# Compressed keys in one buffer with the local keys, and compressed values padded to 128 rows

## The edit

The compressed keys move behind the 640 local keys in the same buffers, and the score over the last 128 local keys and the 64 compressed keys is one pair of 192 columns. The compressed values get 64 rows of zeros more, and the weights are transposed in full tiles of 128 columns: columns 704 to 767 of `prob` are cleared by GpSimd, behind item 7's transposes and ahead of the table load for items 8 to 15. ORDER is another list; the part around item 8 is shown.

```diff
-S7 MG0:1 Wh E T6 PV5 COk:0 COk:1 CHv:0 CHv:1 X7 L6 K1.0:0 Wh N7 O3 K1.0:1 O5 E PV6
-S8 Wh T7 K1.1:0 X8 L7 K1.1:1 N8 Wl E Wl
-S9 L8 E T8 PV7 K0.0:0 X9 O7 N9 E Wl COv:0
-S10 COv:1 K0.0:1 E Wh X10 T9 PV8 Q1:0 Wl K0.1:0 Wh L9 Wh N10 Wl Wl
...
+S7 Wh E COk:0 T6 PV5 COk:1 CHv:0 X7 L6 CHv:1 N7 Wh O3 O5 K1.0:0 E PV6
+S8 Wh T7 K1.0:1 K1.1:0 X8 L7 K1.1:1 N8 Wl E Wl
+S9 E L8 T8 PV7 K0.0:0 X9 O7 N9 Wl E COv:0
+S10 COv:1 E Wh K0.0:1 T9 X10 PV8 Q1:0 Wl K0.1:0 Wh L9 Wh N10 Wl Wl Wh
...
-            [(f"kwa{g}", [P, WCOLS], r32) for g in range(NG)] + [(f"kwb{g}", [P, WCOLS], r32) for g in range(NG)]
-            + [(f"kca{g}", [P, CP], r32) for g in range(NG)] + [(f"kcb{g}", [P, CP], r32) for g in range(NG)]
-            + [("v_win", [P, NT - WT0, NG, 2 * DH], r32), ("v_cmp", [CP, NG, 2 * DH], r32), ("pos", [P, 2, CMP_STRIDE // 2, 2])],
+            [(f"kwa{g}", [P, WCOLS + CP], r32) for g in range(NG)] + [(f"kwb{g}", [P, WCOLS + CP], r32) for g in range(NG)]
+            + [("v_win", [P, NT - WT0, NG, 2 * DH], r32), ("v_cmp", [P, NG, 2 * DH], r32), ("pos", [P, 2, CMP_STRIDE // 2, 2])],
...
                 pool.dma_start(ident[:, :], ident_in).then_inc(s_ident, 16)
+                nc.gpsimd.memset(v_cmp[CP:P, :, :].bitcast(f32), 0.0).then_inc(s_pad, 1)
...
-                    pool.dma_start(kwb[g][DH:AUG, :], key_pos_in[:, WT0 * P:]).then_inc(s_aug, 16)
-                    pool.dma_start(kcb[g][DH:AUG, :], cmp_pos_in).then_inc(s_aug, 16)
+                    pool.dma_start(kwb[g][DH:AUG, 0:WCOLS], key_pos_in[:, WT0 * P:]).then_inc(s_aug, 16)
+                    pool.dma_start(kwb[g][DH:AUG, WCOLS:WCOLS + CP], cmp_pos_in).then_inc(s_aug, 16)
...
+                pool.wait_ge(s_pad, 1)
+                pool.wait_ge(s_t, NH)
+                nc.gpsimd.memset(prob[:, WCOLS + CP:WCOLS + P], 0.0).then_inc(s_pad, 1)
 
                 pool.wait_ge(s_max, STAT0[NH])
                 pool.dma_start(table[:, 0:WCOLS + CP], tab_wc_in).then_inc(s_tab, 16)
...
-                        parts = [(kwa[g], kwb[g], 0, 0, HALF), (kwa[g], kwb[g], HALF, HALF, WCOLS), (kca[g], kcb[g], 0, WCOLS, WCOLS + CP)]
+                        parts = [(kwa[g], kwb[g], 0, 0, HALF), (kwa[g], kwb[g], HALF, HALF, WCOLS + CP)]
...
                     if item(i)[0] == "wc":
-                        last = nc.tensor.transpose(turned[0:CP, n:n + P], prob[:, n:n + CP], ident[:, :])
+                        if i == NH:
+                            pe.wait_ge(s_pad, 2)
+                        last = nc.tensor.transpose(turned[:, n:n + P], prob[:, n:n + P], ident[:, :])
...
-                        tiles = [(v_win[:, t, h // HPG, :], P) for t in range(NT - WT0)] + [(v_cmp[:, h // HPG, :], CP)]
+                        tiles = [(v_win[:, t, h // HPG, :], P) for t in range(NT - WT0)] + [(v_cmp[:, h // HPG, :], P)]
```

More of the change, by code:

```diff
@@ L123 @@
 ORDER = """
-SQ0 NM0 SQ1 NM1 Wh Wl XT0 SQ2 NM2 XT1 VN7:0 Wh SQ3 Wl SQ4 NM3 NM4 XT2 VN3:0 VN3:1 SQ5 VN7:1 E Wh E NM5 XT3 Wh XT4
-    VN4:0 VN4:1 GW VN5:0 E SQ6 VN5:1 Wl Wl NM6 E XT5 Q0:0 Wh SQ7 Wl NM7 XT6 VN6:0 VN6:1 E Wh Wl XT7 Q0:1 Wh Wl E
-    Kslc.0:0 Kslc.0:1 Kslc.1:0 E QT0 Kslc.1:1 QE0 VT:0 E VT:1 Wh Wh Wl
+SQ0 NM0 SQ1 NM1 Wh Wl XT0 SQ2 NM2 XT1 VN7:0 Wh SQ3 Wl SQ4 NM3 NM4 XT2 VN3:0 VN3:1 SQ5 VN7:1 E Wh E NM5 XT3 Wh XT4 VN4:0 VN4:1
+    GW VN5:0 E SQ6 VN5:1 Wl Wl NM6 E XT5 Q0:0 Wh SQ7 Wl NM7 XT6 VN6:0 VN6:1 E Wh Wl XT7 Q0:1 Wh Wl E Kslc.0:0 Kslc.0:1 Kslc.1:0
+    E QT0 Kslc.1:1 QE0 VT:0 E VT:1 Wh Wh Wl
 S0 E VTT Ck.0:0 Wl X0 N0 VTE Ck.0:1 T0
@@ L130 @@
 S3 T2 CHk:0 CHk:1 Kwin.1:0 Wl X3 L2 Kwin.1:1 N3 E Wl E
-S4 T3 PV2 Cv.0:0 Cv.0:1 L3 X4 N4 O1 PV3 E T4
-S5 Cv.1:0 Wh L4 X5 N5 Wl
-S6 Cv.1:1 Wh Wh Wl X6 T5 MG0:0 PV4 Wl N6 L5 E E
-S7 MG0:1 Wh E T6 PV5 COk:0 COk:1 CHv:0 CHv:1 X7 L6 K1.0:0 Wh N7 O3 K1.0:1 O5 E PV6
-S8 Wh T7 K1.1:0 X8 L7 K1.1:1 N8 Wl E Wl
-S9 L8 E T8 PV7 K0.0:0 X9 O7 N9 E Wl COv:0
-S10 COv:1 K0.0:1 E Wh X10 T9 PV8 Q1:0 Wl K0.1:0 Wh L9 Wh N10 Wl Wl
-S11 Wh X11 E T10 Q1:1 PV9 Wl N11 Wh L10 O9
-S12 K0.1:1 E T11 PV10 V0.0:0 X12 L11 V0.0:1 N12 Wl
@@ L140 @@
[L140 to L147, removed]
+S4 Cv.0:0 T3 PV2 Cv.0:1 X4 L3 N4 O1 PV3 E Wh T4
@@ new lines @@
+S5 Wl X5 N5 L4 Cv.1:0
+S6 Wh Wh Cv.1:1 Wl X6 T5 MG0:0 PV4 Wl L5 N6 E MG0:1 E
+S7 Wh E COk:0 T6 PV5 COk:1 CHv:0 X7 L6 CHv:1 N7 Wh O3 O5 K1.0:0 E PV6
+S8 Wh T7 K1.0:1 K1.1:0 X8 L7 K1.1:1 N8 Wl E Wl
+S9 E L8 T8 PV7 K0.0:0 X9 O7 N9 Wl E COv:0
+S10 COv:1 E Wh K0.0:1 T9 X10 PV8 Q1:0 Wl K0.1:0 Wh L9 Wh N10 Wl Wl Wh
+S11 E X11 T10 Q1:1 Wl N11 PV9 Wh L10 O9
+S12 K0.1:1 E T11 PV10 X12 V0.0:0 V0.0:1 L11 N12 T12 Wl
+S13 N13 E PV11 L12 V0.1:0 X13 V0.1:1 Wh Wl O11
+S14 L13 T13 PV12 Z0:0 X14 N14 E PV13 Wh Wh Wl
@@ L148 @@
+S15 T14 V0.2:0 Wl X15 Z0:1 N15 L14 Wh E T15 PV14 V0.2:1 L15 O13 Wh QT1 Wl PV15 V0.3:0 Wl E QE1 V0.3:1
+S16 Wh Wh Z1:0 Wl Wh Wl E X16 Z1:1 N16 Wl
+S17 T16 K2.0:0 L16 X17 K2.0:1 O15 Wh E ZT0 N17 PV16 G0
+S18 E T17 L17 Wl Wl Wh X18 Wl K2.1:0 K2.1:1 Wh N18
+S19 PV17 E X19 T18 V1.0:0 V1.0:1 N19 L18 Wh E Wl Wh Wl T19 Wh Wl
+S20 PV18 MG1:0 V1.1:0 Wh MG1:1 X20 V1.1:1 N20 L19 E Wh E
 S21 O17 X21 T20 V1.2:0 V1.2:1 Wl N21 PV19 K3.0:0 E K3.0:1 O19 L20 K3.1:0 E K3.1:1 Wl V1.3:0 Wh Wl E V1.3:1 E
 S22 Wh Wh T21 PV20 BRnsa.0:0 Wl X22 BRnsa.0:1 L21 Wh N22 PV21 E Wl O21
-S23 Wh Wh T22 MG2:0 Wl X23 Wl MG3:0 Wh N23 L22 Wl Wh PV22 Wl Wh T23 MG2:1 Wl Wh Wh PV23 E L23 Wl Wh MG3:1 Wl O23 Wh Wl
-    ZT1 Wh BRnsa.1:0 E G1 BRnsa.1:1 Wl BRdil.0:0 Wh E BRdil.0:1 BRdil.1:0 E Wh Wh BRdil.1:1 Wl MT0 E Wh Wh ME0 MT1 Wl
-    WO.0:0 Wl ME1 Wh Wh Wh Wl WO.1:0 Wh Wl Wl WO.0:1 WO.1:1 E E
+S23 Wh Wh T22 MG2:0 Wl X23 Wl MG3:0 Wh N23 L22 Wl Wh PV22 Wl Wh T23 MG2:1 Wl Wh Wh PV23 E L23 Wl Wh MG3:1 Wl O23 Wh Wl ZT1 Wh
+    BRnsa.1:0 E G1 BRnsa.1:1 Wl BRdil.0:0 Wh E BRdil.0:1 BRdil.1:0 E Wh Wh BRdil.1:1 Wl MT0 E Wh Wh ME0 MT1 Wl WO.0:0 Wl ME1 Wh
+    Wh Wh Wl WO.1:0 Wh Wl Wl WO.0:1 WO.1:1 E E
@@ L319, in program @@
         wc_set, late = region(
-            [(f"kwa{g}", [P, WCOLS], r32) for g in range(NG)] + [(f"kwb{g}", [P, WCOLS], r32) for g in range(NG)]
-            + [(f"kca{g}", [P, CP], r32) for g in range(NG)] + [(f"kcb{g}", [P, CP], r32) for g in range(NG)]
-            + [("v_win", [P, NT - WT0, NG, 2 * DH], r32), ("v_cmp", [CP, NG, 2 * DH], r32), ("pos", [P, 2, CMP_STRIDE // 2, 2])],
+            [(f"kwa{g}", [P, WCOLS + CP], r32) for g in range(NG)] + [(f"kwb{g}", [P, WCOLS + CP], r32) for g in range(NG)]
+            + [("v_win", [P, NT - WT0, NG, 2 * DH], r32), ("v_cmp", [P, NG, 2 * DH], r32), ("pos", [P, 2, CMP_STRIDE // 2, 2])],
             [("silu", [P, 2, HALF]), ("v2", [P, NT, 2, 2 * DH], r32), ("og_nsa_h", [P, NPAIR, P], r32), ("og_nsa_l", [P, NPAIR, P], r32),
              ("o_dil", [P, NPAIR, P])])
-        kwa, kwb, kca, kcb, (v_win, v_cmp, pos) = wc_set[0:2], wc_set[2:4], wc_set[4:6], wc_set[6:8], wc_set[8:]
+        kwa, kwb, (v_win, v_cmp, pos) = wc_set[0:2], wc_set[2:4], wc_set[4:]
         silu, v2, og_nsa, o_dil = late[0], late[1], late[2:4], late[4]
@@ L349, in program @@
         s_const, s_ident, s_gpos, s_tab, s_aug, s_w1, s_w2 = (sem(n) for n in ("s_const", "s_ident", "s_gpos", "s_tab", "s_aug", "s_w1", "s_w2"))
-        s_aug1, s_slope, s_tail = sem("s_aug1"), sem("s_slope"), sem("s_tail")
+        s_aug1, s_slope, s_tail, s_pad = sem("s_aug1"), sem("s_slope"), sem("s_tail"), sem("s_pad")
         s_x = [sem(f"s_x{i}") for i in range(3)]
@@ L799, in evict @@
                     elif kind == "K" or u == ("CO", 0):
-                        a, _, c0 = key_buffers(u) if kind == "K" else (kca, kcb, 0)
+                        a, _, c0 = key_buffers(u) if kind == "K" else (kwa, kwb, WCOLS)
                         n = u[3] - u[2] if kind == "K" else CP
@@ L818, in evict @@
                     elif kind == "CO":
-                        nc.scalar.activation(v_cmp[:, :, 0:DH], ps[0:CP, b, 0:P].rearrange("p (g d) -> p g d", d=DH), ACT.Copy).then_inc(s_eh, 1)
+                        nc.scalar.activation(v_cmp[0:CP, :, 0:DH], ps[0:CP, b, 0:P].rearrange("p (g d) -> p g d", d=DH), ACT.Copy).then_inc(s_eh, 1)
                     elif kind == "Z":
@@ L954, in evict @@
                     elif kind == "K" or u == ("CO", 0):
-                        a, l, c0 = key_buffers(u) if kind == "K" else (kca, kcb, 0)
+                        a, l, c0 = key_buffers(u) if kind == "K" else (kwa, kwb, WCOLS)
                         n = u[3] - u[2] if kind == "K" else CP
@@ L999, in evict @@
                     elif kind == "CO":
-                        nc.vector.tensor_tensor(v_cmp[:, :, DH:2 * DH], ps[0:CP, b, 0:P].rearrange("p (g d) -> p g d", d=DH),
-                                                v_cmp[:, :, 0:DH].bitcast(f32), ALU.subtract).then_inc(s_free[b], 1)
+                        nc.vector.tensor_tensor(v_cmp[0:CP, :, DH:2 * DH], ps[0:CP, b, 0:P].rearrange("p (g d) -> p g d", d=DH),
+                                                v_cmp[0:CP, :, 0:DH].bitcast(f32), ALU.subtract).then_inc(s_free[b], 1)
                     elif u == ("Q", 0):
```

## What the kernel has to compute

```python
k_cmp = nsa_compress(kv[:, :, 0], pos_k, w1_k, w2_k)       # 63 compressed keys
v_cmp = nsa_compress(kv[:, :, 1], pos_v, w1_v, w2_v)
...
s_c = einsum('bghqd,bgnd->bghqn', qb, k_cmp) - slope * dist_c
p_c, _ = masked_softmax(s_c, dist_c >= 0)
o_c = einsum('bghqn,bgnd->bghqd', p_c, v_cmp)
...
s_w = einsum('bghqd,bgkd->bghqk', qb, kw) - slope * dist_w   # keys of the window
p_w, _ = masked_softmax(s_w, mask_w)
o_w = einsum('bghqk,bgkd->bghqd', p_w, vw)
return o_c, o_s, o_w          # then gates[0] * o_c + gates[1] * o_s + gates[2] * o_w
```

## Baseline

| | |
|---|---|
| time, median of 3 runs | 332.88 us (332.75 to 333.41) |
| the profiled execution's own span, slowest core | 330.6 us (cores: 326.2 to 330.6) |
| TensorE busy (PE) | 304.6 us, 92% |
| VectorE, ScalarE, GpSimd busy | 232.9, 205.5, 24.0 us |
| chain that ended last | PE 80%, DVE 10%, DMA 5%, ACT 3% |
| PE busy in 60 to 280 us | 219.9 of 220 us, granted clock 1.00 |
| VectorE busy in 126 to 183 us | 46.1 of 57 us |
| load of the table for items 8 to 15 | issued at 121.7 us, 3.3 us to landing |
| load of the first table | 8.6 us to landing |

### Profiler output for the unedited kernel

One profiled execution on the slowest core, in us unless ns is written; L12 is line 12 of the kernel. 1 busy time (PEld: TensorE's weight loads), 2 busy tenths in 40 slices (PEclk: granted clock), 3 DMA queues, 4 the chain that ended last, 5 costly groups with the idle time before them and its releaser, 6 DMA issues.

```text
span 330.6 us, 4802 instructions; the slowest of 8 cores (326.2 to 330.6 us)
## 1 busy us (share of the span) xinstructions
PE 304.6 (92%) x1809; PEld 267.5 (81%) x1809; DVE 232.9 (70%) x420; ACT 205.5 (62%) x345; POOL 24.0 (7%) x29
## 2 busy tenths in 40 slices
PE   0498999999999999999999999999999999996792
PEld 0398988889988888888998998889999898785581
DVE  0597952758888867989767776777545548995973
ACT  1778665734554576776745476788564558969322
POOL 1060000000000010000000100000000000036230
PEclk9999999999999999999999999999999999997898
DMA  6798661121120510315221542306235048888401
GB/s 159 282 273 270 191 214 43 63 65 63 58 70 0 179 47 15 127 64 189 66 65 63 164 154 67 128 0 193 63 127 192 0 129 241 269 255 281 163 0 63
DMA packets 16406, 41.83 MB, mean 127 GB/s; under 512 B 1632, under 2 KB 7808, under 8 KB 16256
## 3 DMA queue, kind: packets, MB, share of 16 engines
q1 hardware_dynamic: 14976, 37.23, 34.8%
q0 software_dynamic: 1264, 3.78, 3.7%
q10 hardware_dynamic: 144, 0.52, 0.7%
HBM read 41.00 MB, written 0.52 MB: 126 GB/s over the span
## 4 chain that ended last, share of the span: by engine, by line
PE 80%; DVE 10%; DMA 5%; ACT 3%; issue 2%; SPq 0%; ACTq 0%; DVEq 0%
PE ps L518 20%; PE ps L519 19%; PE ps L520 19%; PE ps L719 6%; PE ps L690 5%; DMA xt<-in_x 5%; PE ps L673 3%; PE ps L672 3%; DVE wl L938 3%; DVE xl L938 1%; PE ps L629 1%; DVE pt L1118 1%; PE ps L530 1%; DVE xn L1047 1%; DVE prob L1093 1%
## 5 line engine op out<-in xcount | busy, mean ns | idle before, releaser
L518 PE MATMUL ps<-wh,xh 128*128 128x256 f32 (+1 forms) x224 | 71.8, 321 | 1.4 <-issue 0.7
L519 PE MATMUL ps<-wl,xh 128*128 128x256 f32 (+1 forms) x224 | 69.6, 311 | 0.0
L520 PE MATMUL ps<-wh,xl 128*128 128x256 f32 (+1 forms) x224 | 69.6, 311 | 0.0
L938 DVE TENSOR_TENSOR wl<-raw,wh 128x1024 fp32r<-128x1024 f32 x47 | 58.9, 1266 | 6.2 <-ACT wh L773 5.9
L773 ACT ACTIVATE wh<-raw 128x1024 fp32r<-128x1024 f32 x48 | 49.6, 1054 | 19.1 <-PE ps L520 17.9
L518 PE MATMUL ps<-xh,wh 128*128 128x512 f32 (+2 forms) x136 | 52.2, 384 | 0.0
L520 PE MATMUL ps<-xh,wl 128*128 128x512 f32 (+2 forms) x136 | 51.4, 378 | 0.0
L519 PE MATMUL ps<-xl,wh 128*128 128x512 f32 (+2 forms) x136 | 51.3, 377 | 0.0
L518 PEld LDWEIGHTS ps<-wh,xh 128*128 128x128 f32 x224 | 43.0, 192 | 4.6 <-issue 0.9
L520 PEld LDWEIGHTS ps<-wh,xl 128*128 128x128 f32 x224 | 42.9, 192 | 2.3
L519 PEld LDWEIGHTS ps<-wl,xh 128*128 128x128 f32 x224 | 43.0, 192 | 1.8
(11 more groups left out here) (192 smaller groups left out, 481.1 us busy)
## 6 DMA issues: line engine op xcount, KB each, us to landing
raw<-in_w_chunks SPq DMA_DIRECT2D x50, 512.0 KB, 3.9
xt<-in_x SPq DMA_DIRECT2D x8, 512.0 KB, 7.8
over_h<-in_w_chunks SPq DMA_DIRECT2D x6, 512.0 KB, 6.1
over_l<-in_w_chunks SPq DMA_DIRECT2D x6, 512.0 KB, 6.8
w<-in_w POOLq DMA_DIRECT2D x1, 1024.0 KB, 6.6
norm_gb<-in_norm_g ACTq DMA_DIRECT2D x1, 512.0 KB, 8.3
table<-in_tab_slc POOLq DMA_DIRECT2D x1, 512.0 KB, 8.6
table<-in_tab_dil POOLq DMA_DIRECT2D x1, 512.0 KB, 5.2
```

Of the source, the lines that this page charges most:

```text
L518: nc.tensor.matmul(dst, lh, rh, start=first, stop=False, skip_group_check=True)
L519: nc.tensor.matmul(dst, lh, rl, start=False, stop=False, skip_group_check=True)
L520: return nc.tensor.matmul(dst, ll, rh, start=False, stop=last, skip_group_check=True)
L938: nc.vector.tensor_tensor(low, given, high.bitcast(f32), ALU.subtract).then_inc(s_wl, 1)
```

## Measured

Run time went up by 0.59%.

| | before | changed |
|---|---|---|
| median of five runs | 332.75 us (331.99 to 333.41) | 334.33 us (333.86 to 335.85) |
| ratio to before | | 1.0059, 95% interval 1.0035 to 1.0083 |
| the profiled execution's own span, slowest core | 330.6 us | 333.0 us |
| spans of the eight cores | 326.2 to 330.6 us | 328.3 to 333.0 us |

The changed kernel is slower by about 0.6%, where 3.3 us off had been forecast. Some executions ran in a slower state of the chip, with a lower granted clock on one die or both and 347 us or more in all (two of the 19 of the kernel before in the series of experiments, six of the 12 of the kernel with one line of the list put back); they are left out of all medians and ratios.

The account below looks back on a forecast made before the run. TensorE was taken as the bound, busy without a gap at full clock from about 60 to 280 us. Terms 1.1 + 2.4 + 0.7 - 0.6 = 3.6 us off, 0.3 kept for the table: 329.6 us, range 328.4 to 332.2.

Parts of the forecast that it names:

- keep their work: VectorE and ScalarE were said to keep their work; the sum holds no term for the new ORDER list.
- Four short score matmuls: Scores on TensorE: two 192-column matmuls at 0.23 us replace four taking 0.37; 0.14 us less per head, 1.1 us for eight.
- The compressed values over 128 rows instead of 64: Values on TensorE: weight load overlaps again, 0.65 us should become 0.36; 0.3 us less per head, 2.4 us in all.
- The matmul ahead: Values on TensorE: the start ahead of the 64-row matmul looked about 0.1 us late; 0.7 us less for eight.
- the full-width last transposes: Transposes of weights on TensorE: the full-width last one may cost 0.08 us more per head, 0.6 us.
- The late table: GpSimd's request for heads 8 to 15 waits for head 7's transposes: VectorE loses some 3.3 us once, 0.3 us kept.
- The way that the prediction named for the other side: Table delay runs through VectorE's queue into TensorE's: 5 us or more lost, about 335 us; slower had a chance of 0.09.
- A slow load: Table load for heads 8 to 15 as slow as the first table's 8.6 us, part of the way to about 335 us.

## Review

### Why the prediction was wrong

The prediction said 329.6 us, from 328.4 to 332.2, and faster with a chance of 0.84. Measured were 334.33 us, slower by a ratio of 1.0059.

**The main cause is the rewritten ORDER list,** the one order of steps that all engines go through, and the step of the prediction that failed is that it put this list at nothing. Run alone on the old buffers, the list made the kernel slower by 5.5 us, from the 333.10 of the kernel before in the same series to 338.64 (ratio 1.0155), and lengthened the way from the first item's score to the last one's by 4.05 us (an item is the attention of one head; there are 24). About half of that is one place: three cuts of weights stand on VectorE ahead of item 18's normalisation, 3.49 us, and TensorE waits 1.94 us for what comes of it. With that single line of the list put back in the changed kernel, the stop was gone and the ratio to before went from 1.0059 to 0.9991. Where the other half of the 4.05 us goes was not tested. The prediction counted the half units between two steps around item 8, the place where the GpSimd change acted, and said of the other engines only that they "keep their work". They did keep it (VectorE 231.8 us busy against 232.9); what changed was its order, and TensorE waited for it.

**The saving came, term by term but for one.** Four short score matmuls became one pair of 192 columns, put at 0.14 us less per head; where nothing stops them they take 0.21 us (125.51 to 125.72) against 0.37, so 0.16 less. The compressed values over 128 rows instead of 64 were put at 0.3 us less per head, and the distance to the second matmul behind went from 0.65 to 0.35 us. The matmul ahead was put at 0.1 us less and went from 0.21 to 0.12. The cost that was set against them, 0.6 us for the full-width last transposes, wasn't there: in both kernels the next matmul starts 0.03 us behind that transpose. An estimate from these distances is 8 x (0.16 + 0.3 + 0.09) = 4.4 us. The new buffers and padding with the old list and a table that isn't late took 3.74 us off the way between the first and the last score, with a stop of 0.5 us on it that the kernel before lacks. So it is partly luck that 3.74 is so close to the 3.6 forecast. In time it was 4.5 us, 333.10 to 328.61 (0.9863, interval 0.9805 to 0.9920).

The Trainium skill says in "TensorEngine Tiling (Array Packing)", section "Key Properties", that changing the tiling mode drains TensorE. By that rule a lone 64-row tile between 128-row ones pays on both sides. The trace agrees: the matmul ahead of it takes 0.21 us to the next start, the 64-row one 0.31 and the 512-column one behind it 0.34, against 0.12, 0.12 and 0.23 with 128 rows.

**The late table was mis-sized.** GpSimd's load of the table for items 8 to 15 now waits for item 7's transposes; it was forecast to cost VectorE 3.3 us and TensorE only 0.3, as three half key units (parts of the key projections) stand between on TensorE. The request came at 128.14 us instead of 121.7, and VectorE's first reduction at 131.42 instead of 129.09, after 0.83 us of waiting for the table. It then reached TensorE. All eight cores have two stops, of 0.41 to 0.53 us for item 9's probabilities and of 0.54 us for the low part of the compressed values (they are split into a high and a low part), about 1.0 us together, and with the new list alone on the old buffers neither is there. Counted from item 0's score, VectorE starts item 8's reduction 0.9 us later than with the list alone (68.82 against 67.89, core 3) and item 9's scaling still 0.8 later (81.77 against 80.99). The account by distances gives about the same: 3.74 saved, 4.05 lost to the list and 1.16 behind at the last score leave 0.85 us. The changed kernel with only the table requested first was not run, so that the two stops are the table's is read from the trace and not tested. With the old list, where two such units stand there, the late table cost 3.1 us between the first and the last score and 4.2 us in all.

**The clock was not in the sum.** In the changed kernel six of eight cores fell from 2.4 to 1.2 GHz for 3.4 us, about a microsecond after TensorE's 1.9 us stop. Between the scores of items 19 and 20 a core with the fall took 12.96 us and one without 11.46, so 1.5 us. The ends partly make up for it: the way from the last score to the end, which has a half-clock stretch near 300 us on six cores before and on four after, is 51.7 us in the mean of the cores before and 51.2 after. In the mean of the cores that is an estimate of 1.1 us lost (six eighths of 1.5) and 0.5 us given back, 0.6 us net; with the 1.16 us it makes 1.8, and the medians are 1.6 us apart. What the fall hangs on is shown as far as this: no core fell there once the stop was taken away. Why two cores with the same stop did not fall stays open.

The way that the prediction named for the other side, the late table running through VectorE's queue into TensorE's, is a true one, but at about 1 us it is the smaller part of this outcome. A slow load had no part in it: the table landed 3.0 to 3.6 us after its request, not 8.6.

### What to carry to other kernels

When a change comes with a new schedule, cost the schedule as a change of its own: for every step that the bottleneck engine waits for, add up what now stands ahead of it in the queue of the engine that feeds it. Deferrable work (here the cuts of weights) belongs behind the normalisation that TensorE's next step needs, never three in a row ahead of it. And a small new wait on a queue delays all that stands behind it: issue the long load first, then wait for the small clearing.

### What the runs showed of the hardware

- A stop of TensorE can cost more than itself. Behind one of 1.8 to 1.9 us the granted clock fell to 0.50 for 3.4 us on 6, 5 and 4 of 8 cores in three kernels (the changed one, the list alone, the new buffers with the old list and the late table). In the first two this took about 1.5 us more from a core. In the third it took only 0.1 to 0.5, as the cores that did not fall stopped for VectorE instead.
- A matmul over 64 rows in a stream of 128-row ones costs 0.3 us more than one with its rows padded with zeros: 0.65 against 0.35 us to the start of the second matmul behind it. The matmul ahead of it takes 0.09 us more too (0.21 against 0.12).
- Two matmuls of 192 columns take the stream 0.21 us, and four of 128, 128, 64 and 64 columns, the same 384 in all, 0.37.
